# An encoder layer on eight cores: another order at three places, and 36 unread transposes at the start

## What was changed

- 36 transposes of the identity into bank 0, read by nobody, stand on TensorE after the transposes of the first two tiles; the first projections follow them.
- The third q projection of slot 0 moves ahead of the products of the bias, on TensorE and on ScalarE.
- GpSimd issues the second half of w_in only after the skewed bias has landed.
- The first 25 uses of the ring of banks go round five banks (3 to 7), the later ones round three.
- In the steps with n % 4 == 0 TensorE's order changes from pooling map, transposed probabilities, w_out's rows to w_out's rows, transposed probabilities, pooling map.
- In the feed-forward network's first group tile 5 is normed on VectorE before the down product of tile 2 is, and TensorE transposes tile 5 between the two halves of the down product of tile 2.
- GpSimd computes the second norm's factors before the window sums of its step.

```diff
         if g == 0:
-            out = [("norm", 3), ("down", 0), ("down", 1), ("norm", 4), ("down", 2), ("norm", 5)]
+            out = [("norm", 3), ("down", 0), ("down", 1), ("norm", 4), ("norm", 5), ("down", 2)]
...
-    ring = itertools.cycle((3, 4, 5))
+    ring = itertools.chain((3, 4, 5, 6, 7) * 5, itertools.cycle((3, 4, 5)))
...
+            def keep_warm(n):
+                for _ in range(n):
+                    pe.transpose(PSB[1][:, 800:928], ident[:], ident[:])
...
             norm_transposes("n1", 1, next(ring))
-            for z in z_of(0, 4, 1):
+            keep_warm(36)
+            for z in z_of(0, 4, 1, 3):
                 proj(0, z)
...
-            for z in z_of(0, 3):
-                proj(0, z)
             for n in range(STEPS):
...
+                rows_first = cc == 0 and n in WO_AT and WO_AT[n] < 16
+                if rows_first:
+                    w_out_rows(WO_AT[n])
+                if 0 <= n - LAG < NITEM:
+                    p_transposes(n - LAG)
                 if 1 <= i < 9 and cc == 0:
                     pool_map(i - 1)
-                if 0 <= n - LAG < NITEM:
-                    p_transposes(n - LAG)
...
-                if n in WO_AT and WO_AT[n] < 16:
+                if n in WO_AT and WO_AT[n] < 16 and not rows_first:
                     w_out_rows(WO_AT[n])
...
                     if what == "norm":
+                        if t == 5:
+                            down(2, 0)
                         norm_transposes("n2", t, 6 + GROUPS[g + 1].index(t) % 2)
...
                         for hf in range(2):
                             down(1, hf, 14)
-                        down(2, 0)
...
-            for z in z_of(0, 4, 1):
+            for z in z_of(0, 4, 1, 3):
                 qk_copy(0, z)
             for t in range(2, 4):
                 row_squares("n1", t)
-            for z in z_of(0, 3):
-                qk_copy(0, z)
...
             pool.wait_ge(ld_wA[0], 16)
+            pool.wait_ge(ld_hk, 48)
             pool.dma_start(out=wA[:, :, 640:1280], in_=w_in_v[:, :, 640:1280]).then_inc(ld_wA[1], 16)
...
+                if n in HB2_AT:
+                    rstd("n2", HB2_AT[n])
...
-                if n in HB2_AT:
-                    rstd("n2", HB2_AT[n])
```

## What the kernel has to compute

```python
z = rmsnorm(x, g_mix_pre) @ w_in                       # D = 1024 -> q 512 | k 128 | v 128 | u 512
a = sliding_window_attention(q, k, v, rel_bias, sinks) # 8 heads, chunks of 64, window of 128
m = (trailing_means(u, windows=(2, 4, 8, 16)) - u) @ w_pool * scale
x = x + rmsnorm(concat(a, m) @ w_out, g_mix_post)
h = rmsnorm(x, g_ffn_pre)
x = x + rmsnorm((silu(h @ w_gate) * (h @ w_up)) @ w_down, g_ffn_post)   # D_FF = 2816
x = x + sigmoid(x @ w_ple_gate) * (p @ w_ple)
```

## Baseline

| what | before |
|---|---|
| median of 3 runs | 853.12 us (852.87 to 855.34) |
| the profiled execution: its time, and the span of its slowest core | 852.36 us, 850.6 us |
| TensorE busy, products | 793.0 us, 93% of the span |
| VectorE, ScalarE, GpSimd busy | 347.2, 305.3, 211.0 us |
| TensorE busy and granted clock, 25 to 50 us | 19.29 of 25 us, 0.80 and 0.79 |
| TensorE busy and granted clock, 100 to 200 us | 90.91 of 100 us, 0.98 |
| TensorE busy and granted clock, 360 to 380 us | 17.97 of 20 us, 0.86 |
| TensorE busy and granted clock, 450 to 850 us | 393.67 of 400 us, 1.00 |

### Its profile

How to read it: one execution, slowest core, us unless ns; L and a number is a source line. 1 busy time by engine, 2 the same in 40 slices (tenths; PEclk the granted TensorE clock), 3 DMA queues, 4 the chain that set the end, 5 groups by cost and what they waited for, 6 DMA issues and landing times.

```text
span 850.6 us, 13533 instructions; the slowest of 8 cores (841.7 to 850.6 us)
## 1 busy us (share of the span) xinstructions
PE 793.0 (93%) x5296; PEld 479.8 (56%) x5296; DVE 347.2 (41%) x765; ACT 305.3 (36%) x750; POOL 211.0 (25%) x278
## 2 busy tenths in 40 slices
PE   3689999989889999799999999999999999999997
PEld 2467666655545555355554555555554678466643
DVE  3374777775564531413223422232222324242125
ACT  1375777776443231222321333123230224131123
POOL 2175676655441121300131002310030103100010
PEclk9798999999999999999999999999999999999999
DMA  8899799932139889531220122101120013111001
GB/s 158 167 210 188 148 210 211 228 127 83 75 81 185 194 158 217 97 62 53 78 100 1 42 67 75 50 1 57 53 89 12 4 53 102 39 33 61 1 2 62
DMA packets 38511, 81.55 MB, mean 96 GB/s; under 512 B 3816, under 2 KB 20074, under 8 KB 38449
## 3 DMA queue, kind: packets, MB, share of 16 engines
q0 software_dynamic: 22800, 32.02, 23.4%
q1 hardware_dynamic: 14641, 48.03, 16.5%
q10 hardware_dynamic: 1008, 0.65, 0.4%
HBM read 89.01 MB, written 17.66 MB: 125 GB/s over the span
## 4 chain that ended last, share of the span: by engine, by line
PE 55%; DVE 1%; issue 1%; POOL 0%; ACT 0%; ACTq 0%; DVEq 0%
PE PS L601 16%; PE PS L585 15%; PE PS L578 15%; PE PS L670 6%; PE PS L663 2%; PE PS L622 1%; PE PS L405 1%; PE PS L650 0%; DVE PS L1224 0%; PE PS L613 0%; DVE PS L1245 0%; DVE xn L1228 0%; POOL stats L1379 0%; DVE xn L1247 0%; ACT sig_hb L933 0%
## 5 line engine op out<-in xcount | busy, mean ns | idle before, releaser
L578 PE MATMUL PS<-hT,wg 128*128 128x384 bf16 (+2 forms) x1056 | 180.5, 314 | 5.9 <-DVE hT L1088 5.9
L585 PE MATMUL PS<-hT,wu 128*128 128x384 bf16 (+2 forms) x1056 | 179.6, 313 | 0.8 <-DVE actT L1215 0.8
L578 PEld LDWEIGHTS PS<-hT,wg 128*128 128x128 bf16 x1056 | 102.3, 98 | 61.5 <-DVE hT L1088 6.0
L585 PEld LDWEIGHTS PS<-hT,wu 128*128 128x128 bf16 x1056 | 103.5, 98 | 55.7 <-DVE actT L1215 1.0
L1215 DVE TENSOR_TENSOR actT<-PS,sg 128x384 bf16<-128x384 f32 (+2 forms) x116 | 60.1, 518 | 163.4 <-PE PS L585 148.7
L896 ACT ACTIVATE sg<-PS 128x384 f32<-128x384 f32 (+2 forms) x116 | 53.3, 459 | 143.8 <-PE PS L578 113.9
L422 PE MATMUL PS<-hT,wA 128*128 128x256 bf16 (+1 forms) x576 | 76.4, 289 | 5.9 <-DVE uTs L1128 2.9
L1376 POOL TENSOR_SCALAR stats<-stats 128x1 f32<-128x1 f32 (+1 forms) x50 | 12.2, 245 | 275.1 <-ACT hb L802 123.7
L1224 DVE SCALAR_TENSOR_TENSOR PS<-PS,stats,gb 128x1024 f32<-128x1024 f32 x16 | 20.7, 1291 | 128.0 <-POOL stats L1379 128.0
L1420 POOL TENSOR_TENSOR Pn<-Sb,stats 128x768 bf16<-128x768 f32 (+3 forms) x36 | 47.5, 1318 | 98.4 <-DVE stats L1178 90.9
L422 PEld LDWEIGHTS PS<-hT,wA 128*128 128x128 bf16 x576 | 57.8, 102 | 17.3 <-issue 3.6
(11 more groups left out here) (170 smaller groups left out, 1021.8 us busy)
## 6 DMA issues: line engine op xcount, KB each, us to landing
xn<-x_p SPq DMA_DIRECT2D x16, 512.0 KB, 7.7
xr<-x_p SPq DMA_DIRECT2D x16, 512.0 KB, 6.1
sc_x<-xr SPq DMA_DIRECT2D x16, 512.0 KB, 7.3
xn<-sc_x SPq DMA_DIRECT2D x16, 512.0 KB, 4.4
xn<-sc_x POOLq DMA_DIRECT2D x11, 512.0 KB, 3.7
y_p<-xn SPq DMA_DIRECT2D x11, 512.0 KB, 2.8
wg<-w_gate POOLq DMA_DIRECT2D x4, 1024.0 KB, 15.0
wu<-w_up POOLq DMA_DIRECT2D x4, 1024.0 KB, 21.1
```

What stands on the lines that cost most here:

```text
L578: m = pe.matmul(PF[gbank][:, 0:n], wg[blk][:, k, cc:cc + 128], hT2[:, k, 0:n], start=(k == 0), stop=(k == 7))
L585: m = pe.matmul(PF[ubank][:, 0:n], wu[blk][:, k, cc:cc + 128], hT2[:, k, 0:n], start=(k == 0), stop=(k == 7))
```

## Timing with the edit

New time over old: 0.9958, so close to no change.

| what | before | after |
|---|---|---|
| median | 853.54 us (21 executions) | 850.76 us (21 executions) |
| ratio, after to before | | 0.9958 (95% interval 0.9944 to 0.9972) |
| the profiled execution: its time, and the span of its slowest core | 852.36 us, 850.6 us | 852.36 us, 850.5 us |
| mean span of the eight cores in the profiled execution | 845.5 us | 844.0 us |

The change made the kernel 0.42% faster, some 3.6 us, where 7 us were forecast. The profiled execution happens to be one of after's slower ones, so its span says little.

A forecast was written before the change was run, and what follows sets the result against it. TensorE was taken to bound the kernel, busy 793 of 850.6 us; terms of -2.4, -4.5 and -1 us summed to about -8 us, giving 846 us, with 840 to 851.5 us to hold 8 times in 10.

The forecast's parts named there:

- The first group's end: Feed-forward first group: with tile 5 first, its scaling on VectorE starts about 2.4 us sooner, some 3.4 us of wait left: -2.4 us.
- The order of the steps: One step in four: w_out's rows in front cover the pooling map's wait nearly whole and a quarter of the probabilities': -4.5 us.
- its way to a slower kernel: Steps: later pooling map holds up ScalarE's exponentials, transposed probabilities wait; with w_in's second half late, 857 us; slower: 0.08.
- The start: Kernel start: transposes cost nothing; bias lands some 4 us earlier, w_in's second half is issued some 5 us later: -1 us.

## Review

### What the prediction had right and what wrong

The main cause of the measured outcome, a gain of 0.42% instead of the 0.83% of the forecast (846 of 853.1 us): the new order of the steps, which was to bring 4.5 us, takes back 3 to 4 us of what two other parts gain (tile 5's earlier norm, and GpSimd's factors ahead of the window sums). With the steps' order put back alone the kernel took 843.9 to 846.6 us, a ratio to before of 0.9917 (0.9887 to 0.9948), against 0.9958 (0.9944 to 0.9972) with the whole change; the difference of the ratios is worth 3.5 us. The whole change was not measured beside it and the intervals meet at the edge, but two kernels with the new order were, on the same chip: the whole change with the second half of w_in not held back took 845.8 to 848.9 us, and the whole change without the early factors 848.1 to 855.1. What the traces add is that the stretch of the steps, from the first product with w_out to the first one of its last tile, is 219.0 us without the new order and 222.0 us with it, and that no core of the one reaches the other's (217.2 to 220.8 and 220.9 to 224.5).

- **The first group's end: right.** Tile 5 scaled ahead of tile 2's norm was to save 2.4 us, and the gate product's wait fell from 5.87 to 3.40 us, on every core. This part was not run alone.
- **The order of the steps: the step that failed.** The forecast put w_out's rows in front and counted the pooling map's wait nearly whole and a quarter of the probabilities' as gained, 4.5 us. The map's wait did go, from 7.9 to 0.3 us in the mean of the cores, but the probabilities' rose from 7.8 to 14.5 us. ScalarE copies the pooling map before it makes the exponentials of the step; with w_out's rows first it stood 3.73 us for that map, and all behind it came later, to the copy that frees the bank of the transposed probabilities: in that step, on core 6 at the full clock, it took 6.62 us from one such copy to the next with the old order put back alone and 9.02 us with the new. With the copy of the pooling map moved behind the exponentials, TensorE's new order kept, it took 7.27 us, the stretch of the steps fell from 222.0 to 217.7 us and the ratio to 0.9906 (0.9869 to 0.9943, two executions). How much of that the moved copy would gain in the old order too is open. Some 4 us of the probabilities' 14.5 have another reason: in step 4 no rows of w_out stand in front, and the new order merely exchanges a wait of the map for one of the probabilities. The forecast named the path over ScalarE as its way to a slower kernel and left it out of the sum. Without the early factors the new order neither gained nor lost: the stretch of the steps was 223.9 us, before 224.0.
- **GpSimd's factors ahead of the window sums: not in the sum at all.** Before, TensorE lost 3.52 us in one step, at the end of a chain from the window sums over the factor, ScalarE's scaling and its next copy; after, 0.48 us. It is so on all eight cores. With this and the group's end alone the kernel took 845.8 us, 0.9919 (0.9888 to 0.9950), and the stretch of the steps was 3.9 us shorter than before; beside the new order it was 1.9 us shorter. The forecast took the probabilities' 7.8 us for a wait spread over every step, where they were eight or nine waits on each core and one of them 3.5 us; the longest single wait would have shown it.
- **The start: about as forecast, for other reasons.** One microsecond was to be won. The forecast took from the slowest core that TensorE stood 5.01 us until the bias had landed. The other seven had no such wait: on core 3 the bias products followed the projections at 24.03 us. The transposes took 3.04 to 4.05 us, less than the 4.5 forecast, and did make the projections faster (113 to 124 ns each over the eight cores, against 157 to 205). Nothing of it arrives, because TensorE then waits 2.4 to 6.8 us for w_in's second half. That half was issued 4.3 us later than before, where some 5 were forecast, and landed only 1.8 us later, in the mean of the cores. Without the transposes the ratio was 0.9972 (0.9917 to 1.0027), with the second half of w_in not held back 0.9951 (0.993 to 0.9973): neither is told apart from the whole change.
- **The sum.** The measured time lies inside the forecast's range of 840 to 851.5 us partly by luck: a gain that the forecast had not counted, the early factors, stood in for a part of the 4.5 us that did not come. In the two profiled executions the mean span of the cores fell by only 1.6 us: about -2 us at the group's end, -2 us in the steps and -0.7 us behind them, +1.7 us up to the first V rows, +0.2 us from there to w_out and +1.3 us on the way to the last third of w_down. The V rows and that last term scatter between executions: the load of that third took 22 to 29 us to land over all kernels here, and TensorE's mean wait for it was 0.2 us before, 1.4 us after and 0.3 to 0.9 us in the six others. That the change causes them is not shown.

### What to carry to other kernels

When work is put in front of a waiting product to cover its wait, look at who reads that product on the other engines and what stands behind the reader in that engine's fixed order; the wait comes back there. Read waits singly, not in sums over a loop: one of 3.5 us with a chain of its own is a target that the sum hides. Compare a step in two kernels only at the same granted clock. And take the start from several cores, since the page of the profile shows only the slowest, whose waits can be its own.

### What the runs showed of the hardware

The step stretch got 2.0 us shorter with the sum of its waits unchanged (19.2 and 19.8 us). What fell is the busy time of TensorE, with its clock: in the mean of the cores it was busy for 204.3 us of the stretch before and for 202.0 after, at a mean granted clock of 0.977 and 0.990. On core 6 the granted clock over 160 to 200 us and 200 to 240 us (us, then busy us of each engine, clock, share and rate of DMA) was, before:

```profile
160.00:200.00 40.00, 36.31 (x309) 24.81 (x308) 24.96 (x85) 27.57 (x88) 23.77 (x26) 0.91 0.39 126
200.00:240.00 40.00, 31.77 (x235) 18.57 (x233) 23.34 (x75) 19.54 (x64) 17.86 (x21) 0.91 0.27 94
```

and after:

```profile
160.00:200.00 40.00, 32.55 (x305) 22.52 (x303) 26.52 (x85) 29.53 (x100) 23.96 (x26) 1.00 0.33 113
200.00:240.00 40.00, 35.03 (x264) 21.38 (x263) 24.89 (x81) 20.71 (x67) 17.88 (x22) 0.96 0.27 93
```

At 1.00 the whole stretch ran at 2.4 GHz; 0.91 and 0.96 are mixtures with 1.2 GHz. Before, these 80 us held three long waits of TensorE, of 3.06, 2.90 and 3.52 us, and on core 6 the products behind each were slow: eight small products of the V rows took 1.03 us, eight projection products 2.31 us, the first four of w_out 1.59 us. After the change the third wait was gone (0.48 us, then 1.03 us for those four), and behind the first, again of 3.06 us, the eight small products took 0.62 us. The same wait does not always do the same. Behind the wait of 3.06 us the eight small products took 1.03 or 1.04 us on three cores before, and 0.62 us on the other five and on all eight after. Behind the wait of 2.90 us the eight projection products took 1.78 to 2.32 us on seven cores and 1.26 us on one, in either kernel. Behind the wait of 3.52 us the products of w_out were slow on five cores of eight. The Trainium skill, page "TensorE: Matmul & The Clock Gate", section "HAM oscillation — how this bites in real kernels", says that a wait of TensorE between groups of products can bring back the low clock, so that the next group starts slow. The trace agrees on 5 of 8 cores behind the wait of 3.52 us and on 14 of 16 behind that of 2.90 us, but only on 3 of 16 behind that of 3.06 us.

The clock won at the start brought nothing. TensorE's 40 projection products took 6.76 us on one core without the transposes and 4.53 us with them ahead, and the kernel's time did not move beyond its interval, because the wait behind them was for something else.
